# One buffer instead of two for the expert rows, and gate rows kept in on-chip memory, in a one-core encoder kernel

### What does this kernel compute?

```python
combine = einsum('tke,tk->te', one_hot(expert_id, 32), e_w)      # two experts per token, with weights
def expert_step(acc, (wg, wu, wd, cw)):
    hh = silu(x @ wg) * (x @ wu)                                  # 1024 -> 256
    return acc + (hh * cw[:, None]) @ wd                          # 256 -> 1024
xp = xp + g2 * y                                                  # g2: the last of six modulation rows
y_prompt = rmsnorm(xp, norm_final)
```

### Which lines change?

The change has two parts, made in one edit.

- `g2` becomes a tile of the scope that holds the last three stages. `mix_out` still fills it, and `finish` reads it where it lies. The DRAM tensor `gate2`, the store at L1130 with SP's wait before it, the two loads at L1813 and L1814 and DVE's wait for them are gone.
- The two buffers `y[0]` and `y[1]` of the experts become one `y`, and the two semaphores `scattered` become one. ACT and DVE now wait, from p = 1, for the scatter of step p-1 (`scattered` at least 16 p) before they copy step p.

```diff
@@ build
-            gate2=nc.dram_tensor("gate2", (2, D), F32, kind="Internal").ap(),
@@
         with ExitStack() as c:
+            g2 = c.enter_context(nc.sbuf_tensor("gate2_rows", [P, 2, D], F32))
             route = Scope(nc, c, "route")
...
-                mix_out(nc, Scope(nc, c2, "mix"), a, o, k)
+                mix_out(nc, Scope(nc, c2, "mix"), a, o, k, g2)
...
-                finish(nc, Scope(nc, c2, "fin"), a, o, k)
+                finish(nc, Scope(nc, c2, "fin"), a, o, k, g2)
@@ mix_out
-    g1, sh2, a2, g2 = (s.sb(n, [P, 2, D]) for n in ("gate1_rows", "shift2_rows", "scale2_rows", "gate2_rows"))
+    g1, sh2, a2 = (s.sb(n, [P, 2, D]) for n in ("gate1_rows", "shift2_rows", "scale2_rows"))
@@
-        sp.wait_ge(gate_out, 2 * len(GATES))
-        sp.dma_start(k["gate2"].rearrange("n d -> (n d)").unsqueeze(0), g2[0:1, :, :].rearrange("p n d -> p (n d)")).then_inc(g2_stored, 16)
         over_steps(sp, step)
-        sp.wait_ge(g2_stored, 16)
         sp.wait_ge(h2_stored, 16 * (NT + 1))
@@ experts
-    y = [s.sb(f"y{j}", [P, D]) for j in range(2)]
+    y = s.sb("y", [P, D])
@@ POOL
-            pool.indirect_dma_start(k["yrows"], bass.IndirectOffsetOnAxis(ap=entry[:, p, 1:2], axis=0), y[p % 2][:, :], None,
-                                    bounds_check=2 * TOK - 1, oob_is_err=False).then_inc(scattered[p % 2], 16)
+            pool.indirect_dma_start(k["yrows"], bass.IndirectOffsetOnAxis(ap=entry[:, p, 1:2], axis=0), y[:, :], None,
+                                    bounds_check=2 * TOK - 1, oob_is_err=False).then_inc(scattered, 16)
@@
-        alone(pool, scattered[0], 16 * n, waited)
-        alone(pool, scattered[1], 16 * n, waited)
+        alone(pool, scattered, 32 * n, waited)
@@ ACT
-            if p >= 2:
-                act.wait_ge(scattered[p % 2], 16 * (p // 2))
-            act.activation(y[p % 2][:, 0:512], y_ps[:, 0:512], ACT.Copy, scale=entry[:, p, 2:3].bitcast(F32))\
+            if p:
+                act.wait_ge(scattered, 16 * p)
+            act.activation(y[:, 0:512], y_ps[:, 0:512], ACT.Copy, scale=entry[:, p, 2:3].bitcast(F32))\
                .then_inc(y_out_act, 1)
@@ DVE
-            if p >= 2:
-                dve.wait_ge(scattered[p % 2], 16 * (p // 2))
-            dve.tensor_scalar(y[p % 2][:, 512:1024], y_ps[:, 512:1024], entry[:, p, 2:3].bitcast(F32), None, ALU.mult)\
+            if p:
+                dve.wait_ge(scattered, 16 * p)
+            dve.tensor_scalar(y[:, 512:1024], y_ps[:, 512:1024], entry[:, p, 2:3].bitcast(F32), None, ALU.mult)\
                .then_inc(y_out_dve, 1)
@@ finish
-    g2 = s.sb("gate2", [P, 2, D])
@@
-        act.dma_start(g2[:, 0, :], rep(k["gate2"][0], 0, P)).then_inc(gate_ld, 16)
-        act.dma_start(g2[0:DEC, 1, :], rep(k["gate2"][1], 0, DEC)).then_inc(gate_ld, 16)
@@
-        dve.wait_ge(gate_ld, 32)
```

More of the change, by code:

```diff
@@ L1017, in _, with mix_out @@
         rows_out(*last)
-def mix_out(nc, s, a, o, k):
+def mix_out(nc, s, a, o, k, g2):
     consts, vecs, mod, rows_all, route = k["consts"], k["vecs"], k["mod"], k["rows_all"], k["route"]
@@ L1079, in mix_out @@
     ld, gate_cols, gate_ready, gate_out = s.sem("ld"), s.sem("gate_cols"), s.sem("gate_ready"), s.sem("gate_out")
-    half_set, scaled, zeroed, g2_stored = s.sem("half_set"), s.sem("scaled"), s.sem("zeroed"), s.sem("g2_stored")
+    half_set, scaled, zeroed = s.sem("half_set"), s.sem("scaled"), s.sem("zeroed")
     osq_done, hms_done, hr_done, on_ready = s.sem("osq_done"), s.sem("hms_done"), s.sem("hr_done"), s.sem("on_ready")
@@ L1467, in experts @@
     listed = [s.sem(f"listed{j}") for j in range(4)]
-    gathered, scattered = [s.sem(f"gathered{j}") for j in range(3)], [s.sem(f"scattered{j}") for j in range(2)]
+    gathered, scattered = [s.sem(f"gathered{j}") for j in range(3)], s.sem("scattered")
     gu_ld, dn_ld = [s.sem(f"gu_ld{j}") for j in range(3)], [s.sem(f"dn_ld{j}") for j in range(2)]
@@ L1765, in _, with finish @@
         in_rounds(dve, look(dve, T_ROUNDS, 0, 1, ROUNDS), body)
-def finish(nc, s, a, o, k):
+def finish(nc, s, a, o, k, g2):
     rows_all, ident = k["rows_all"], k["consts"][:, K_ID:K_ID + P]
@@ L1775, in finish @@
     norm = s.sb("norm", [P, D])
-    g2 = s.sb("gate2", [P, 2, D])
     sum_ps = [s.ps(f"sum{j}", [P, D]) for j in range(4)]
-    norm_ld, gate_ld, half_set = s.sem("norm_ld"), s.sem("gate_ld"), s.sem("half_set")
+    norm_ld, half_set = s.sem("norm_ld"), s.sem("half_set")
     y_ld = [s.sem(f"y_ld{t}") for t in range(TILES)]
```

### Where does the old version spend its time?

One profiled execution on the slowest core, in us unless ns is written; L12 is line 12 of the kernel. 1 busy time (PEld: TensorE's weight loads), 2 busy tenths in 40 slices (PEclk: granted clock), 3 DMA queues, 4 the chain that ended last, 5 costly groups with the idle time before them and its releaser, 6 DMA issues. The chain is left out here.

```text
span 1337.2 us, 19897 instructions
## 1 busy us (share of the span) xinstructions
PE 1162.6 (87%) x7175; PEld 767.6 (57%) x7175; DVE 519.6 (39%) x1320; ACT 342.2 (26%) x854; POOL 295.2 (22%) x233
## 2 busy tenths in 40 slices
PE   3778999999999999999876999972599989999936
PEld 1436988888888888888765454531233333333312
DVE  2432244444444454545553276646012212111118
ACT  3432133333333333333443221210011101111102
POOL 2031212121211212020001455632222222221001
PEclk9578999999999999999997999985799989999968
DMA  9772112011101212030212111112999999999556
GB/s 374 287 281 68 52 38 61 30 53 37 43 29 33 91 48 76 6 103 1 72 48 103 48 48 63 47 40 79 420 422 421 411 380 397 402 420 373 210 209 242
DMA packets 53764, 219.35 MB, mean 164 GB/s; under 512 B 9937, under 2 KB 26713, under 8 KB 42785
## 3 DMA queue, kind: packets, MB, share of 16 engines
q1 hardware_dynamic: 36914, 117.27, 23.9%
q10 hardware_dynamic: 7856, 82.84, 15.0%
q0 software_dynamic: 8896, 17.93, 3.5%
HBM read 197.41 MB, written 30.04 MB: 170 GB/s over the span
## 5 line engine op out<-in xcount | busy, mean ns | idle before, releaser
L729 PE MATMUL att_piece_ps<-hT_hi,w_hi 128*128 128x384 f32 (+1 forms) x528 | 185.7, 352 | 2.2 <-PEq L163 0.8
L1599 PE MATMUL moe_gu_ps<-moe_a_gu_sb,moe_xT_sb 128*64 x416 | 184.4, 596 | 3.7 <-DVE moe_xT_sb L1741 2.0
L1602 PE MATMUL moe_gu_ps<-moe_b_gu_sb,moe_xT_sb 128*64 128x512 f32 x416 | 184.4, 597 | 0.0
L729 PE MATMUL att_piece_ps<-hT_hi,w_lo 128*128 128x384 f32 (+1 forms) x528 | 174.0, 330 | 0.0
L729 PE MATMUL att_piece_ps<-hT_lo,w_hi 128*128 128x384 f32 (+1 forms) x528 | 173.6, 329 | 0.0
L916 DVE COPY att_pT_sb<-att_pT_ps 128x512 f32<-128x512 f32 (+2 forms) x192 | 94.5, 520 | 135.2 <-PE att_pT_ps L790 134.6
L1203 PE MATMUL mix_y_ps<-mix_w_out_sb,mix_oT_sb 128*128 128x512 f32 (+1 forms) x288 | 130.4, 612 | 2.2 <-ACT mix_oT_sb L1271 2.2
L1599 PEld LDWEIGHTS moe_gu_ps<-moe_a_gu_sb,moe_xT_sb 128*64 128x64 f32 x416 | 56.9, 138 | 123.7 <-issue 123.7
L977 ACT ACTIVATE att_probs_sb<-att_probs_sb,att_nmax_sb 128x640 f32<-128x640 f32 (+5 forms) x144 | 101.2, 703 | 43.5 <-DVE att_nmax_sb L902 42.7
L902 DVE CUSTOM_DVE_ANT_0 att_probs_sb<-att_s_ps,att_bias_sb 128x640 f32<-128x640 f32 (+5 forms) x144 | 95.2, 661 | 27.1 <-PE att_s_ps L778 14.7
L729 PEld LDWEIGHTS att_piece_ps<-hT_hi,w_hi 128*128 128x128 f32 x528 | 100.0, 189 | 9.6 <-issue 4.7
(11 more groups left out here) (278 smaller groups left out, 1756.5 us busy)
## 6 DMA issues: line engine op xcount, KB each, us to landing
moe_b_gu_sb<-in_w_gu ACTq DMA_DIRECT2D x26, 2048.0 KB, 19.2
moe_b_dn_sb<-in_w_dn ACTq DMA_DIRECT2D x26, 1024.0 KB, 12.8
moe_a_gu_sb<-in_w_gu SPq DMA_DIRECT2D x10, 2048.0 KB, 13.4
keep_rows_all_sb<-in_w_ada SPq DMA_DIRECT2D x8, 2048.0 KB, 12.1
att_w_raw_sb<-in_w_qkv SPq DMA_DIRECT2D x21, 512.0 KB, 3.3
moe_a_dn_sb<-in_w_dn SPq DMA_DIRECT2D x10, 1024.0 KB, 20.4
in_w_ada_sb<-in_w_ada SPq DMA_DIRECT2D x4, 2048.0 KB, 10.9
in_x_sb<-in_x_prompt SPq DMA_DIRECT2D x8, 512.0 KB, 7.0
```

The lines of the kernel that those rows point to most:

```text
L729: ins = pe.matmul(bank[:, 0:hi - lo], w[:, kind, kc, :], x[:, kc, lo:hi], start=(m == 0), stop=(m == 3 * NC - 1))
L1599: pe.matmul(gu_ps[p % 2][LANE[0], :], xT[:, c, LANE[0]], a_gu[:, bass.ds(slot, 1), c, :].rearrange("p a n -> p (a n)"), start=(c == 0), st ...
L1602: ins = pe.matmul(gu_ps[p % 2][LANE[1], :], xT[:, c, LANE[1]], b_gu[p % 3][:, c, :], start=(c == 0), stop=(c == NC - 1))
```

### What were the times without the change?

| | us |
|---|---|
| median of 3 runs | 1339.14 (1337.17 to 1339.44) |
| the profiled execution | 1339.44 |
| its span, first to last instruction | 1337.2 |
| PE busy | 1162.6 (87% of the span) |
| DVE busy | 519.6 (39%) |
| ACT busy | 342.2 (26%) |
| POOL busy | 295.2 (22%) |
| copies of the experts' steps (L1699), first to last start | 973.1 to 1272.9 |
| first transfer issued by `finish` | 1284.5 |

### What happened to the run time?

The edit cost 1.7% of the run time.

| | before | changed | prediction |
|---|---|---|---|
| median of the timed runs, us | 1338.16 | 1360.72 | 1371 (1350 to 1410) |
| ratio, 95% interval | | 1.017 (1.0149 to 1.0191) | 1.024 |
| the profiled execution, us | 1339.44 | 1351.79 | 1371.2 |

The forecast's mechanism took place and its size was too large by two fifths: +32 us forecast, +22.6 us measured.

What follows compares the result with a forecast made beforehand. The prediction took PE and DMA, both full, to bound the experts, with a beat of 11.7 us. 1339.44 + 33.8 for the single buffer - 2.0 for the gate rows = 1371.2, so 1371 us, range 1350 to 1410.

Steps and rivals of the forecast that it cites:

- What bounded the experts, and that a wait would take its place: Experts: PE and DMA both full; with one buffer copies wait for the previous scatter in about 20 steps, +33.8 us.
- The two prices of a step: Experts: 12.5 us between copies in a common step, 15.3 us in each of 7 steps with a load of SP's.
- the clean landing of 13.7 us: Experts: scatter at 1111.8, short q0, beside lane B's loads and SP's 3 MB; gave 15.3 us per SP step.
- the clean 10.9: Experts: scatter at 1100.1, short q0, beside lane B's 3 MB only; its landing time gave 12.5 us per common step.
- The first interval: Experts: the first scatter stands behind the gathers issued before the loop, in both kernels; 19.5 us.
- The last three: Experts' end: one common step at 12.5 us, then two with the weights run out, together 19.5 us as before.
- The bound from below: Experts: +21.8 us with common steps at 11.7; PE's lead could win back 3.6 us seven times, leaving -3.
- The clock: Experts: half clock after PE's idle in 7 SP steps could cost 14 us; put at nothing, kept for the range.
- The gate rows: Start of `finish`: 0.75 MB of loads ahead of tile 0's second half go; -2.0 us, between 0 and 5.0.
- The first, landings that stay near 18 us: Experts: scatters still wait for all weights and their gather, +172.6 - 2.0, 1510 us; chance 0.08.
- The second, one DMA rate for both: DMA engines bound both kernels: 0 to +10 us for the experts, -2 for `finish`, 1337 to 1348; chance 0.08.
- The third, faster: q0: scatters land within 10.1 us, no copy waits, the 11.0 us of stalls go too, 1326 us; chance 0.04.

Runs made afterwards that it cites:

- e2: The kernel before with a single y buffer alone, gate rows through DRAM as before: 1362.79 us, 1.0205 of before.
- e3: The changed kernel with ACT's 2 MB load of lane B's first weights issued behind the copy of x instead of ahead of it: 1347.58 us, 1.0070 of before.
- e5: The changed kernel without lane B's 2 MB weight load from p = 3 on, so results are wrong and only time counts: 1321.74 us, 0.9889 of before.
- e0: The changed kernel measured and profiled again, no edit: 1363.07 us, 1.0183 of before; its profiled execution took 1364.34 us.
- e7: The kernel before with three y buffers, and the gate rows' loads moved to SP's queue, the prompt's behind tile 0, the sample's last: 1334.53 us, 0.9976.
- e1: The kernel before, two y buffers kept, with the prompt's gate rows on chip and the sample's row still through DRAM: 1335.25 us, 0.9981 of before.

### Why was the prediction right, and where it was not?

**What bounded the experts, and that a wait would take its place: right.** 23 waits against the 20 forecast, landings of 11.4 us at the median in the forecast 9 to 14, DMA's share 0.86 to 0.96 in the two stretches shown, no wait of PE for a gather. e2 puts the loss in this part alone, e3 and e5 show what the wait is made of: medians of 11.6 (e0), 9.6 and 6.6 us as the 2 MB load is there, later, and gone. The Trainium skill, page "DMA: Bandwidth & Descriptors", section on queues, rings and completion order, says that each DMA engine goes round robin over the queues that have work. The three medians agree with that in their order; how the engines shared their time packet by packet no run here shows.

**The two prices of a step: wrong one by one, near in their mean.** The forecast was 12.5 us for 14 common steps and 15.3 for the 7 with a load of SP's, 282.1 us for the 21 intervals behind the first. They took 276.2 us in the first profile (copies at 987.6 and 1263.8), 13.2 each, and 283.1 us in e0's, 13.5 each. The split does not show: the 7 intervals in which SP issued average 13.2 us in the first profile and 13.5 in e0's, and the others 13.1 and 13.5. The step that failed is that the clean landing of 13.7 us, which had both loads at once, would stand for all of SP's, and the clean 10.9 for the rest. SP issues on `y_ready`, which now comes while the copies still wait:

```profile
1078.92 0.34 SPq L1503 DMA_DIRECT2D moe_a_gu_sb<-in_w_gu  x1
```

That is 2.3 us ahead of the copy at 1081.23, and up to 7.2 us ahead of it in other steps, so that its 3 MB lie across two steps. This alone does not explain it: the 7 intervals that come next average 13.1 us in the first profile and 13.6 in e0's, where the remaining 7 have 13.2 and 13.4. Why SP's loads lengthen neither stays open. The common step is 0.7 us dearer than the row at 1100.1 had it, and that the one error made up for the other, so that the mean of the forecast, 13.4, was met, is luck.

**The first interval: right.** 19.5 forecast, 19.6 measured in the first profile and 18.3 in e0's.

**The last three: mis-sized by 7.0 us.** The forecast was 12.5 and 19.5, in sum 32.0; they took 25.0, in both profiles of the changed kernel. The step was to let PE's lead count for little. When the last 2 MB load is through and only 1 MB of weights is issued beside it, the scatter of 1265.5 lands in 5.7 us and the next copy comes after 7.4 us:

```profile
1263.82 0.69 ACT L1695 ACTIVATE moe_y_sb<-moe_y_ps,moe_entries_sb 128x512 f32<-128x512 f32 x1 [9.01 <-DMA expert_rows<-moe_y_sb,moe_entries_sb]
...
1271.24 0.69 ACT L1695 ACTIVATE moe_y_sb<-moe_y_ps,moe_entries_sb 128x512 f32<-128x512 f32 x1 [3.23 <-DMA expert_rows<-moe_y_sb,moe_entries_sb]
```

Below PE's 11.7 us, which fits a `gate_up` that was done during the wait. The bound from below named this lead (3.6 us each); the sum left it out where no load kept the scatter slow. That is 5.1 of the 7.0 us. Of the rest, 1.7 us are the last interval, 6.3 us at a granted clock of 1.00, where the kernel before took 8.0 at 0.79. ACT also stood 8.5 us before a copy (195.4 over 23) and not the 6 to 7 of the forecast; that the same lead made it longer is not tested.

**The clock: right to keep it out of the sum.** In the interval from 1056.6 the granted clock was 0.73:

```profile
1056.60:1069.20 12.60, 10.59 (x40) 4.64 (x42) 2.29 (x4) 1.67 (x3) 3.03 (x3) 0.73 0.99 410
```

The copies waited for the scatter there all the same, and the interval was 12.6 us, no longer than the mean. Where PE is what the steps wait for, the clock does cost, and the prediction overlooked that in the kernel before. Its two intervals from 1067.13 to 1098.49 took 31.4 us, 8.0 more than two beats. PE was idle for 4.9 of these, the wait for the gather; for the other 3.1 it was busy longer with the same work, and the row of that stretch has a clock of 0.50. So the 11.0 us of stalls are not all waits, as the prediction's first paragraph has it: some 3 us of them are PE at the lower clock.

**The gate rows: right in sign and cause, 1.5 us too small.** -2.0 forecast, -3.5 in the first profile and -3.3 in e0's. The term took the bytes' time at full rate, 1.9 us; tile 0's second half in fact landed 3.4 and 3.2 us sooner. Why more than the bytes' time is not settled; e7 shows that their place does it.

**The rivals.** The first, landings that stay near 18 us, fell: 11.4. The second, one DMA rate for both, fell: the distances average 12.8 us in the first profile and 13.1 in e0's, and not 12.0. The third, faster, had the right point of decision, landings below 10.1 us. e5, with 6.6, is its world. It is not reached with the weights there, and in e3, with 9.6 at the median, 11 of 26 scatters are still above 10.1.

**A version better than both.** e7 is 0.9976 (0.9959 to 0.9994) of before, and e1 0.9981. Their gain is in `finish`: the experts' distances sum to 299.2 and 299.0 us, as before. The 11 us of stalls in the experts were not won by a third buffer, a later load or an earlier gather; only e5, with 2 MB less per step, is free of them.

### What carries over to other kernels?

Before a buffer is taken from behind a transfer, take the transfer's time to landing in the trace, not its bytes' time, and compare it with the beat less the way to its issue (here 18.1 against 10.1 us): the queue's delay is free only while the second buffer covers it. Then look for a row in which the queue was short, because the median of a full queue is not the price of a short one: the clean rows gave +34 us where the median would have given +173, and the profiles have +21.0 and +26.6. And once a transfer is on the critical path, the order in which other engines issue their loads around it matters: two exchanged lines won 15 us with one buffer, and nothing with two, where the transfer was not on that path.

### What did the hardware show that was not expected?

- With the same bytes and buffers, issuing 2 MB behind instead of ahead of the copy of x moved the scatters' median landing from 11.6 us (e0) to 9.6 us (e3), and leaving the load out to 6.6 us (e5); the last scatter, with no weights beside it, took 3.2 to 4.2 us.
- 0.75 MB of loads issued on another queue in the same half microsecond as a 0.5 MB load delayed it by 3.4 us (8.2 against 4.8), almost twice what they take at 414 GB/s; 0.25 MB left there still cost 2.5 us of it (7.3 in e1).
- Two executions of one kernel differed by 5.7 us ahead of the experts and by 5.6 us in them; single profiles of this kernel should not be compared closer than that.
- In the kernel before, PE's wait of 4.9 us for a gather was followed by work at a granted clock of 0.50, and the same matmuls took 3.1 us longer: the lower clock added more than half of the wait again.
